# A tenth slot for expert weights in the second experts' stage, a later load of one norm row, and another order of work at the end of the two mixers

**Profile.** The page is one execution under the profiler, slowest core; times in us unless marked ns, Lnnn a source line. Parts: engine busy times, 40 slices in busy tenths (PEclk is TensorE's granted clock), DMA queues, the critical chain, the costliest instruction groups (busy, mean ns, idle before and its releaser), DMA issues. The chain is left out here.

```text
span 2085.2 us, 36442 instructions
## 1 busy us (share of the span) xinstructions
PE 1946.6 (93%) x16108; PEld 1376.0 (66%) x16108; DVE 877.5 (42%) x1407; ACT 671.0 (32%) x1136; POOL 62.9 (3%) x103
## 2 busy tenths in 40 slices
PE   6998899887989999898879999999999999999998
PEld 6444344445875444444458888878888888877887
DVE  4011111104651111111146665876665665786663
ACT  2000000003430000000044556665555554566552
POOL 0000000000000000000020000010000000011000
PEclk9999999999999999999999999999999999999999
DMA  9999999997569999999965554336555555324551
GB/s 382 425 427 426 427 426 427 426 427 323 225 242 399 426 427 426 427 426 427 426 283 219 197 182 175 129 111 224 190 182 185 205 189 182 142 105 189 185 198 62
DMA packets 57339, 599.41 MB, mean 287 GB/s; under 512 B 6608, under 2 KB 7120, under 8 KB 10320
## 3 DMA queue, kind: packets, MB, share of 16 engines
q1 hardware_dynamic: 56016, 593.52, 70.6%
q10 hardware_dynamic: 1152, 3.41, 0.5%
HBM read 595.86 MB, written 1.05 MB: 286 GB/s over the span
## 5 line engine op out<-in xcount | busy, mean ns | idle before, releaser
L1921 DVE TENSOR_TENSOR SPLIT<-RING,SPLIT 128x2048 fp32r<-128x2048 f32 (+2 forms) x178 | 398.8, 2255 | 141.3 <-ACT SPLIT L1402 141.1
L705 PE MATMUL PS<-RING,WK 128*32 128x512 f32 x800 | 362.7, 607 | 48.8 <-DMA RING<-in_w_down 27.2
L1071 PE MATMUL PS<-HTB,SPLIT 128*128 128x512 f32 x1152 | 402.8, 396 | 0.0
L1402 ACT ACTIVATE SPLIT<-RING 128x2048 fp32r<-128x2048 f32 (+2 forms) x178 | 332.7, 1887 | 44.1 <-DMA RING<-in_units 44.1
L1072 PE MATMUL PS<-HTB,SPLIT 128*128 128x256 f32 x1152 | 320.4, 278 | 0.0
L705 PEld LDWEIGHTS PS<-RING,WK 128*32 128x32 f32 x800 | 85.6, 112 | 289.2 <-issue 255.7
L1071 PEld LDWEIGHTS PS<-HTB,SPLIT 128*128 128x128 f32 x1152 | 216.2, 188 | 50.9
L1548 ACT ACTIVATE WK<-PS 128x128 f32<-128x128 f32 x64 | 17.7, 277 | 718.4 <-PE PS L675 718.4
L1072 PEld LDWEIGHTS PS<-HTB,SPLIT 128*128 128x128 f32 x1152 | 216.7, 188 | 0.2
L675 PE MATMUL PS<-RING,WK 128*32 128x128 f32 x6272 | 203.5, 275 | 11.9 <-issue 11.0
L675 PEld LDWEIGHTS PS<-RING,WK 128*32 128x32 f32 x6272 | 178.0, 110 | 35.8 <-issue 31.9
(11 more groups left out here) (327 smaller groups left out, 2304.1 us busy)
## 6 DMA issues: line engine op xcount, KB each, us to landing
RING<-in_units SPq DMA_DIRECT2D x171, 1024.0 KB, 4.8
RING<-in_w_up SPq DMA_DIRECT2D x54, 2048.0 KB, 37.5
RING<-in_w_down SPq DMA_DIRECT2D x52, 2048.0 KB, 34.7
RING<-in_w_gate SPq DMA_DIRECT2D x44, 2048.0 KB, 34.6
WK<-in_w_gate SPq DMA_DIRECT2D x20, 2048.0 KB, 36.6
WK<-in_w_up SPq DMA_DIRECT2D x10, 2048.0 KB, 40.3
WK<-in_w_down SPq DMA_DIRECT2D x10, 2048.0 KB, 33.1
RING<-in_units SPq DMA_DIRECT2D x4, 768.0 KB, 15.9
```

The source lines that it names most:

```text
L705: t = pe.matmul(PS[32 * i:32 * i + 32, 4 + h, :], mo.HE[:, pb, 32 * f:32 * f + 32], v[:, c, 512 * h:512 * h + 512], start=f == 0, stop=f == 3)
L1071: pe.matmul(out.rearrange("p (z b n) -> p z b n", z=2, b=2), wh, HTB[:, :, :, c, :], start=start, stop=False)
L1402: ac.activation(unit_part(u, 0), loaded(u), ACT.Copy).then_inc(s_hi, 1)
L1921: dv.tensor_tensor(unit_part(u, 1), loaded(u), unit_part(u, 0).bitcast(F32), ALU.subtract).then_inc(s_lo, 1)
```

**Old kernel.**

| what | before |
|---|---|
| median of 3 runs | 2088.09 us (2087.33 to 2088.58) |
| profiled execution: own time, span | 2086.97 us, 2085.2 us |
| TensorE busy in the span | 1946.6 us (93%) |
| VectorE, ScalarE busy | 877.5 us (42%), 671.0 us (32%) |
| HBM read | 595.86 MB |

**Task.**

```python
def hier_moe(h, rg_w, rg_b, re_w, re_b, w_gate, w_up, w_down):
    # top-1 group, then top-2 experts of the 8 in it, 32 experts of 1024 -> 512 -> 1024
    ...
def second_block(x, ...):
    for l in range(DEPTH):                       # DEPTH = 2
        g = norm_gains[l]
        x = x + 0.5 * _rmsnorm(_swiglu(_rmsnorm(x, g[0]), ffn_w_in[l, 0], ffn_w_out[l, 0]), g[1])
        x = x + _rmsnorm(_mixer(_rmsnorm(x, g[2]), ...), g[3])
        x = x + 0.5 * _rmsnorm(_swiglu(_rmsnorm(x, g[4]), ffn_w_in[l, 1], ffn_w_out[l, 1]), g[5])
    return x

def _mixer(h, w_in, w_out, ...):
    da_q, da_k, da_v, ml_qk, ml_v, ml_o, ml_g = jnp.split((h @ w_in), SPLIT_IDX, axis=-1)
    y_da = _diff_attention(da_q, da_k, da_v, ...)     # ends in an RMS norm per head
    y_ml = _mlstm(ml_qk, ml_v, ml_o, ml_g, ...)       # sigmoid(o) * rmsnorm(num / max(|den|, exp(-m)))
    return jnp.concatenate([y_da, y_ml], axis=-1) @ w_out
```

**Change tried.** The second experts' stage gets a tenth slot, SEAT, over HT and the first two rows of RB, which is moved to lie right behind HT. Its first slab is asked for when the router's products have read HT (`s_lg`); the gain row `ng01`, which lies in RB's first row, is loaded when the last slab there has been used, in the entry to the first feed-forward stage instead of at expert 8. The other stages keep nine or seven slots.

In the mixers the first half of the attention is turned one step earlier; the recurrence's sums are multiplied by the gate into a new tile YS (over DQ) ahead of the root, in two operations for two heads each, so that `close` is one operation with the root for each block of tokens instead of four; GpSimd takes the roots in two operations of four instead of four of two; `sums` has one small VectorE operation less; the turn of the recurrence's first block stands inside the output product of unit 0 for block 1 and goes to other PSUM banks in two halves with a signal each; ScalarE copies the weights of head 2 ahead of the scores of head 3 and splits unit 14 later. The semaphore `s_half` is merged into `s_r0`.

```diff
-NS = 9
+NS = 10
+FIRST_NS = 9
+def slots_of(stage):
+    return NS if stage == "moe1" else FIRST_NS
...
-        n = HOME if stage in UNIT else NS
+        n = HOME if stage in UNIT else slots_of(stage)
...
+        RB = sb("RB", [128, 3, 1024])
+        assert place["RB"] == place["HT"] + 8192
+        SEAT = sb("SEAT", [128, SLOT], at=place["HT"])
...
+        mx.YS = mx.DQ.rearrange("p h n -> p (h n)").rearrange("p (b n) -> p b n", b=2)
... sync_program
                     if s >= HOME and i < NS and stage == "moe1":
                         sp.wait_ge(s_unit, UNIT["ffn00"])
+                        if s == FIRST_NS:
+                            sp.wait_ge(s_lg, 4)
... pool_program
-                    for h in range(4):
-                        inverse_rms(mx.RSM[:, 2 * h:2 * h + 2], mx.SSM[:, 2 * h:2 * h + 2], 128, (s_nsq, 8 * l + 2 * h + 2), 1.0, s_nrs)
+                    for z in range(2):
+                        inverse_rms(mx.RSM[:, 4 * z:4 * z + 4], mx.SSM[:, 4 * z:4 * z + 4], 128, (s_nsq, 8 * l + 4 * z + 4), 1.0, s_nrs)
... pe_mix
             sums(0)
+            turn_attention(0)
             gate_rows(1, 1)
             decays(2)
             sums(1)
-            turn_attention(0)
             turn_attention(1)
...
-            out(0, 1, s_unit)
-            turn_recurrence(0)
+            out(0, 1, s_unit, lambda: turn_recurrence(0))
             turn_recurrence(1)
... scalar_program, enter
                 halves(stage, 1)
+                next_rows("ffn00")
                 hi(u0 + 4)
... next_rows, ffn00
-                    ac.wait_ge(s_x, 2)
+                    ac.wait_ge(*freed([m for m in slabs_in("moe1") if RINGS[m][0] == FIRST_NS][-1]))
... moe
-                        if e == 8 and l == 1:
-                            next_rows("ffn00")
... mix
                 column(2)
+                weights(2)
                 scores(3)
-                weights(2)
...
                 decays(1)
                 sums(0)
-                hi(u0 + 14)
+                attention_turned(0)
                 decays(2)
-                attention_turned(0)
                 attention_turned(1)
                 sums(1)
+                hi(u0 + 14)
                 decays(3)
... vector_program, mix
+                def gated(z):
+                    dv.wait_ge(s_so, 2 * l + 2)
+                    dv.wait_ge(s_ym, 4 * l + 2 * z + 2)
+                    a = 256 * z
+                    dv.tensor_tensor(mx.YS[:, :, a:a + 256], mx.YM[:, :, a:a + 256], mx.SO[:, :, a:a + 256], ALU.mult).then_inc(own.up(), 1)
                 def close(b):
-                    for h in range(4):
-                        y = mx.YM[:, b, h * 128:h * 128 + 128]
-                        dv.scalar_tensor_tensor(y, y, mx.RSM[:, 2 * h + b:2 * h + b + 1], mx.SO[:, b, h * 128:h * 128 + 128], ALU.mult, ALU.mult).then_inc(s_ymn, 1)
+                    rs = mx.RSM.rearrange("p (h b) -> p b h", b=2)[:, b, :]
+                    dv.tensor_tensor(mx.YM[:, b, :].rearrange("p (h n) -> p h n", h=4), mx.YS[:, b, :].rearrange("p (h n) -> p h n", h=4),
+                                     rs.unsqueeze(2).to_broadcast([128, 4, 128]), ALU.mult).then_inc(s_ymn, 1)
...
                 attention_normed(1)
+                attention_turned(0)
                 decays(2)
                 sums(1)
                 decayed(2)
-                attention_turned(0)
                 attention_turned(1)
...
                 lo(u0 + 14)
+                gated(0)
                 sums(2)
                 sums(3)
+                gated(1)
                 close(0)
                 close(1)
```

More of the change, by code:

```diff
@@ L126, in slabs_in @@
     return []
+def slots_of(stage):
+    return NS if stage == "moe1" else FIRST_NS
 def ring_of():
     out, at, held, count = {}, 0, {}, [0] * NS
-    turn = list(range(NS))
+    turn = list(range(FIRST_NS))
     for stage in STAGES:
-        n = HOME if stage in UNIT else NS
+        n = HOME if stage in UNIT else slots_of(stage)
         if slabs_in(stage) and n != len(turn):
@@ L177, in build @@
         HT = sb("HT", [128, 8, 256])
+        RB = sb("RB", [128, 3, 1024])
+        assert place["RB"] == place["HT"] + 8192
+        SEAT = sb("SEAT", [128, SLOT], at=place["HT"])
         CS = sb("CS", [128, NCST])
         VE = sb("VE", [128, NVEC])
-        RB = sb("RB", [128, 3, 1024])
         RR = sb("RR", [128, 80])
@@ L244, in build @@
                              "s_ol"))
-        s_ev, s_gs, s_hv, s_hfh, s_hfl, s_half = (sem(n) for n in ("s_ev", "s_gs", "s_hv", "s_hfh", "s_hfl", "s_half"))
+        s_ev, s_gs, s_hv, s_hfh, s_hfl = (sem(n) for n in ("s_ev", "s_gs", "s_hv", "s_hfh", "s_hfl"))
         (s_r0, s_gr, s_vr, s_vt, s_gv, s_gx, s_gp, s_gwh, s_gwl, s_mq, s_mc, s_dv, s_mrc, s_mp1, s_mw, s_yd0, s_ysq, s_yrs, s_ydn,
@@ L270, in slot_view @@
         def slot_view(s):
-            return RING[:, s, :] if s < HOME else WK[:, WORK - (NS - s) * SLOT:WORK - (NS - s - 1) * SLOT]
+            if s == FIRST_NS:
+                return SEAT[:, :]
+            return RING[:, s, :] if s < HOME else WK[:, WORK - (FIRST_NS - s) * SLOT:WORK - (FIRST_NS - s - 1) * SLOT]
         def slab(name):
@@ L319, in build @@
         mo.A1, mo.A2, mo.A, mo.GM, mo.PO = (al(64).rearrange("p (b n) -> p b n", b=2) for _ in range(5))
-        assert w[0] <= WORK - (NS - HOME) * SLOT, w[0]
+        assert w[0] <= WORK - (FIRST_NS - HOME) * SLOT, w[0]
         mo.GO = SM[:, 128:192].rearrange("p (b n) -> p b n", b=2)
@@ L544, in pool_program @@
                                     1.0 - lam_init(l), s_yrs)
-                    for h in range(4):
-                        inverse_rms(mx.RSM[:, 2 * h:2 * h + 2], mx.SSM[:, 2 * h:2 * h + 2], 128,
-                                    (s_nsq, 8 * l + 2 * h + 2), 1.0, s_nrs)
+                    for z in range(2):
+                        inverse_rms(mx.RSM[:, 4 * z:4 * z + 4], mx.SSM[:, 4 * z:4 * z + 4], 128,
+                                    (s_nsq, 8 * l + 4 * z + 4), 1.0, s_nrs)
                 for b in range(2):
@@ L1128, in pe_ffn @@
             for k in range(7, 11):
-                down(k, (0,), s_half if k == 10 else None)
+                down(k, (0,), s_r0 if k == 10 else None)
             if after:
@@ L1144, in pe_ffn @@
                         elif k == 10:
-                            t.then_inc(s_half, 1)
+                            t.then_inc(s_r0, 1)
         def pe_mix(pe, stage, after):
@@ L1290, in turn_recurrence @@
             def turn_recurrence(b):
-                pe.wait_ge(s_ymn, 8 * l + 4 * b + 4)
-                pe.wait_ge(s_mem, 4 * l + 4)
+                pe.wait_ge(s_ymn, 2 * l + b + 1)
+                pe.wait_ge(*((s_ym, 4 * l + 4) if b else (s_mem, 4 * l + 4)))
                 for i in range(4):
-                    t = pe.transpose(PS[:, 6 + b, i * 128:i * 128 + 128], mx.YM[:, b, i * 128:i * 128 + 128], ident)
-                t.then_inc(s_yt, 1)
+                    t = pe.transpose(PS[:, 6 - 2 * b + i // 2, (i % 2) * 128:(i % 2) * 128 + 128],
+                                     mx.YM[:, b, i * 128:i * 128 + 128], ident)
+                    if i % 2:
+                        t.then_inc(s_yt, 1)
             def out(k, b, done=None, before=None):
@@ L1363, in pe_mix @@
             out(1, 0)
-            out(0, 1, s_unit)
-            turn_recurrence(0)
+            out(0, 1, s_unit, lambda: turn_recurrence(0))
             turn_recurrence(1)
             out(2, 0)
-            out(3, 0, s_half)
+            out(3, 0, s_r0)
             for k in range(1, 4):
@@ L1443, in post @@
                     if last and h == 0:
-                        ac.wait_ge(s_half, len(SECOND) + 1)
+                        ac.wait_ge(s_r0, 3 * len(SECOND) + 1)
                     elif last or h == 0:
-                        ac.wait_ge(*((s_unit, end_unit(stage)) if b else (s_half, j + 1)))
+                        ac.wait_ge(*((s_unit, end_unit(stage)) if b else (s_r0, 3 * j + 3)))
                     else:
@@ L1705, in silu_rows @@
                 def silu_rows(b):
-                    ac.wait_ge(*((s_unit, u0 + 2) if b else (s_r0, 2 * j + 1)))
+                    ac.wait_ge(*((s_unit, u0 + 2) if b else (s_r0, 3 * j + 1)))
                     ac.activation(ff.GR[:, b, :], PS[:, 2 * b, :], ACT.Silu).then_inc(s_gr, 1)
@@ L1791, in attention_turned @@
                 def attention_turned(z):
-                    ac.wait_ge(s_yt, 4 * l + z + 1)
+                    ac.wait_ge(s_yt, 6 * l + z + 1)
                     ac.wait_ge(s_unit, u0 + 11)
@@ L1800, in recurrence_turned @@
                 def recurrence_turned(b):
-                    ac.wait_ge(s_yt, 4 * l + 3 + b)
                     for i in range(4):
-                        ac.activation(HTH[:, b, 4 + i, :], PS[:, 6 + b, i * 128:i * 128 + 128], ACT.Copy,
+                        if i % 2 == 0:
+                            ac.wait_ge(s_yt, 6 * l + 2 + 2 * b + i // 2 + 1)
```

(37 more changed lines are left out.)

**Effect.** About level: a run takes 0.4% less time than it did.

| | before | after |
|---|---|---|
| median of 10 runs | 2087.71 us (2083.74 to 2090.83) | 2079.69 us (2076.46 to 2083.83) |
| ratio, 95% interval | | 0.996 (0.9952 to 0.9968) |
| profiled execution: own time, span | 2086.97 us, 2085.2 us | 2081.74 us, 2079.0 us |
| TensorE busy in the span | 1946.6 us (93%) | 1950.4 us (94%) |

The account below looks back on a forecast made before the run. Weight transfers were taken to bound the second experts' stage, and TensorE what follows. Slab 4.9, row 1.2 and mixers 1.0 us sum to 7.1 us, so 2081.0 us; range 2078.5 to 2085.5 us.

Parts of the forecast that it names:

- The main cause: Second experts' stage, paced by weight transfers: a tenth 2 MB slab asked for ahead of the queue's hole gains 4.9 us.
- The reading of the empty stretch: Before the second experts' stage: queue empty from 624 to 628 us, partly busy two more, worth some 5.0 us.
- That TensorE can follow: Second experts' stage: TensorE waits 13.4 us for down weights, so its own work leaves room for the 4.9 us.
- The rival that saw the experts held by TensorE: Experts' stage gains nothing, the earlier turn stalls both mixers by 1.5 us: 2091 us; chance of slower 0.06.
- The row: The 512 KB norm row leaves the saturated experts' stage for the first feed-forward stage's start: 1.2 us more.
- What follows moves up with it: Behind the second experts' stage: the work is bound by TensorE and moves up with the gain; no separate size.
- The mixers: Each mixer: half the 1.2 us wait for the turned attention goes, the recurrence's earlier turn may cost; 0.5 us gained.

**Why the prediction was right in sum, and which of its steps missed.**

The forecast was 7.1 us faster; 8.0 us came (0.9952 to 0.9968). **The main cause** is what it said: a tenth slab that can be asked for before the first expert starts fills an empty stretch of the transfer queue, and the experts' stage is held by its transfers. From TensorE's turn of rows for the router to the up products of expert 30 (of 0 to 31), the three kernels that ask for the tenth slab early took 435.0, 435.0 and 435.7 us, the three with nine slots 441.9, 438.4 and 439.8 us: 4.8 us less on the mean, where 4.9 us were forecast. These are single executions, and those with nine slots differ by 3.5 us among themselves, so the nearness of 4.8 to 4.9 is not to be leaned on. The two that differ in the slot alone took 435.0 and 439.8 us, and no kernel without the early slab came below 438.4 us. With the slot kept and only its first slab asked for later, that stretch took 440.4 us and the kernel 2084.88 us, and the empty stretch was back. So the slot brought no gain as a slot; it is the one slab ahead of the start that counts. The queue ran at 426 to 427 GB/s behind it in every one of these kernels. The Trainium skill, HBM Reference, section Specifications (TRN2), has a core that streams alone at about 425 GB/s, bounded by its 16 DMA engines; the trace agrees, with 426 to 427.

The reading of the empty stretch was loose at its edges: it was called empty from 624 to 628 us, and by the slices nothing moved from 625 to 628 us only. With the partly filled slices around it, it is worth 5.1 us at 427 GB/s, so the 4.9 us of one slab fit into it all the same.

**That TensorE can follow** was right. Its waits for down weights fell from 13.4 to 8.4 us and those ahead of gate and up products from 3.9 to 1.7 us: 7.2 us together, where the stretch up to expert 30 became 6.9 us shorter in the same two executions. The rival that saw the experts held by TensorE is out: eight more rows of 512 KB in the stage, needed by nobody, made it 8.1 us longer (443.4 against a mean of 435.2 us).

**The row**, forecast at 1.2 us for leaving the stage, is not shown at that price. Eight rows cost 1.0 us each where the hole is filled; the move alone brought 0.4 us up to expert 30 (439.8 against a mean of 440.1 us, within their scatter) or 1.6 us in the medians, with an interval from 3.8 us faster to 0.4 us slower. The row is loaded from ScalarE's queue, the weights from SyncE's. By the Trainium skill, Trainium Kernel Development and Optimization, section Key Constraints, transfers issued from both run on the same 16 engines and interleave; the eight rows agree, as their 8.1 us show.

**"What follows moves up with it"** failed. The end of the experts' stage and the first feed-forward stage gave some of it back. From expert 30's up products to the feed-forward stage's first turn of rows the executions took 26.1 to 29.3 us, the kernel before the least: behind its last gate and up products TensorE waited 1.0 us there, in the whole change 2.5 us, and then worked at a lower granted clock. The whole change's end (stretch, length, busy time of TensorE, of its weight load, VectorE, ScalarE and GpSimd with their instructions, granted clock, DMA share, GB/s):

```profile
1048.00:1053.00 5.00, 4.31 (x123) 3.60 (x121) 0.68 (x1) 0.59 (x1) 0.00 (x0) 1.00 1.01 419
1053.00:1057.00 4.00, 2.23 (x32) 0.99 (x32) 0.49 (x2) 0.28 (x1) 0.00 (x0) 0.89 0.80 299
1057.00:1061.00 4.00, 3.25 (x37) 1.34 (x33) 1.43 (x4) 1.03 (x3) 0.00 (x0) 0.68 1.01 420
```

TensorE was busy for 2.23 of 4 us, and then the clock was 0.68 on the mean of 4 us; the last experts' down products took 2.39 and 2.69 us, where before they took 1.93 us each. With nine slots the same wait was 2.8 us in the kernel with the mixers' new order alone, whose end took 29.3 us, and 2.4 us in the one with the row's move alone (27.6 us), so these runs do not show it to be an effect of the slot. What sets the wait is open.

The first feed-forward stage took 189.7 to 190.0 us in all five kernels with the slot and 188.1 us in all three without. TensorE's waits there are not longer (1.7 us before, 1.3 us after); its products come at another step. Groups of TensorE in 90 us of that stage, 1110 to 1200 us before and 1105 to 1195 us after (busy us, mean ns of one | idle):

```profile
L1071 PE MATMUL PS<-HTB,SPLIT 128*128 128x512 f32 x259 | 90.0, 394 | 0.0
L1072 PE MATMUL PS<-HTB,SPLIT 128*128 128x256 f32 x259 | 71.8, 277 | 0.0
```

```profile
L1087 PE MATMUL PS<-HTB,SPLIT 128*128 128x512 f32 x255 | 90.3, 399 | 0.0
L1088 PE MATMUL PS<-HTB,SPLIT 128*128 128x256 f32 x254 | 71.3, 281 | 0.0
```

259 pairs against 255 in the same time: a pair every 347 ns or every 353 ns. Over the 264 pairs that run at one step this costs 1.7 us. What chooses the step is open: the units lie in the same slots, and moving the row's load out of the entry (190.0 us) or into it without the slot (188.1 us) changed nothing.

**The mixers** were forecast at 0.5 us each, because half of the 1.2 us wait for the turned attention would go and the earlier turn of the recurrence would pay for the rest. They gained 1.1 and 1.0 us, and the step that missed is where. The forecast's part came out smaller than said: behind the attention's last product the mixer got only 0.2 us shorter, since TensorE, which had waited 1.23, 0.40 and 0.66 us, now waits 1.75 us ahead of the recurrence's turn. In the first mixer, after:

```profile
1358.61 0.47 PE L575 MATMUL PS<-SPLIT,HTB 128*128 128x512 f32 x1 [0.45 <-issue]
...
1368.78 0.63 PE L1311 MATMUL PS<-CS,WK 128*128 128x128 f32 x4 [1.75 <-issue]
```

The other 0.9 us, by the traces, come from a line that the forecast passed over: ScalarE copies the weights of head 2 ahead of the exponentials of head 3. Before, its copy came behind them, at 1339.40 us, and TensorE's products of that head waited for it:

```profile
1338.91 0.50 ACT L1766 ACTIVATE WK<-WK,SM 128x256 f32<-128x256 f32 x1
1339.31 0.19 ACT L1766 ACTIVATION_READ_ACCUMULATOR WK<-WK,SM 128x1 f32 x1
1339.40 0.47 ACT L1781 ACTIVATE WK<-PS 128x384 f32<-128x384 f32 x1
```

```profile
1339.01 0.28 PE L561 MATMUL PS<-HTB,SPLIT 128*128 128x256 f32 x1
1339.92 0.49 PE L1261 MATMUL PS<-WK 128*128 128x128 f32 x2 [0.63 <-ACT WK L1781]
```

After, the copy runs at 1332.32 us, ahead of the exponentials at 1333.49 us, and the same products follow without a wait:

```profile
1332.32 0.49 ACT L1798 ACTIVATE WK<-PS 128x384 f32<-128x384 f32 x1
1333.49 0.40 ACT L1783 ACTIVATE WK<-WK,SM 128x128 f32<-128x128 f32 x1 [0.68 <-DVE SM L2470]
```

```profile
1334.99 0.38 PE L1277 MATMUL PS<-WK 128*128 128x128 f32 x2
```

The products of head 2 start 0.91 us behind the product ahead of them before, and 0.12 us after (from 1334.87 us). The copy was not tried alone.

**That the sum came so near is in part luck.** By stage the profiled executions explain 4.5 of their 6.2 us: 4.1 in the experts' stage with its end (6.9 up to expert 30, of which the end took 2.8 back), minus 1.7 in the feed-forward stage, 2.1 in the mixers. A loss of 1.7 us that the forecast did not have stands against 1.1 us more than forecast from the mixers, most of it by another line, and against 1.7 us from where nothing was forecast. Those last 1.7 us lie ahead of the router, where the change alters nothing; all five executions with the slot came there at 604.6 to 606.3 us and all three without at 606.8 to 607.4 us. Whether that is chance or has a cause was not tried.

**What to carry to other kernels.**

Where a stage is held by its transfers, look for the empty slices of its queue at the start rather than at the number of buffers: one buffer that is free before the first release was worth about its bytes over the rate of the queue here (2 MB, 4.9 us by the rate, 4.8 us measured), and the same buffer first filled after that release brought no gain that could be seen (440.4 against 440.0 us). Price a reordering by each engine's in-order queue, line by line: by the traces a single copy moved ahead of an exponential brought more here (0.9 us) than all the work on the end of the mixer (0.2 us). And compare traces by the distance between equal events: it showed a loss of 1.7 us that the total hid.

**What the runs showed of the hardware that was not expected.**

TensorE ran the same sequence of products, 512 and 256 columns in turn and with no wait between them, at a granted clock of 1.00 in two steps: 347 ns a pair (three of the four feed-forward stages of the kernel before) or 353 ns (its third one, and the first one of every kernel with the slot). Each stage has 288 such pairs, with four turns of rows between pairs 8 and 9 and again between pairs 24 and 25. In all eight traces the step changed at such a break and nowhere else: in the first feed-forward stage of the kernel before, the 16 pairs ahead of the second break came every 353 ns and the 264 behind it every 347, in its third one the other way round, and in the first one after the change both parts came every 353 ns. The same instructions took the slower step in the second feed-forward stage too when eight rows had been loaded long before it (189.8 instead of 188.0 us).
